# A hybrid state-space block on eight cores: the input projection in one pass over x, with a ring of x blocks, and everything else behind it

## What was changed

u is now made in one pass over x: for each 128 rows of w_in both halves of its columns are multiplied, and eight banks accumulate (4 to 7 for the first half, 0 to 3 for the second). A block of x (256 rows) is not needed after that, so x lies in a ring of four blocks, and a block is loaded when the one four before it has been used. Only the last two row steps are done half by half, so that the first half of u is out early. All of v, the pooling and all sixteen output tiles are multiplied after u; before, v, the pooling and two output tiles came among the matmuls of u, and the turn of the pooled x too. U holds both halves. There are 22 slots in place of 20, and the order of the stream and its slots are new. `lam_table` builds its first 64 powers from the phase table and radii, `own_states` gives four products to TensorE and no longer two sums, and the skip products go to ScalarE. The second half of the GLU is cut by rows first. The last four tiles of w_down are cut by columns, the very last loaded in two halves.

```diff
-    t = [("u", 0, 0), ("rows", 3, 0), ("u", 0, 1), ("v", 0, 0), ("v", 0, 1), ("v", 0, 2), ("v", 0, 3), ("u", 0, 2), ("v", 1, 0), ("v", 1, 1), ("v", 1, 2), ("v", 1, 3), ("u", 0, 3), ("rows", 1, 0), ("pool", 0, 0), ("rows", 2, 0), ("out", 9, 0), ("rows", 0, 0), ("u", 1, 0), ("out", 8, 0), ("u", 1, 1), ("u", 1, 2), ("u", 1, 3), ...]
+    t = [("u", 0, 0), ("u", 1, 0), ("u", 2, 0), ("rows", 3, 0), ("rows", 2, 0), ("u", 3, 0), ("u", 4, 0), ("rows", 1, 0), ("u", 5, 0), ("v", 1, 0), ("rows", 0, 0), ("u", 6, 0), ("u", 7, 0), ("out", 9, 0), ("v", 0, 2), ("v", 1, 2), ("pool", 0, 0), ("v", 0, 1), ("v", 0, 0), ("v", 1, 1), ("v", 0, 3), ("out", 15, 0), ("out", 11, 0), ("v", 1, 3), ("out", 12, 0), ("out", 10, 0), ("glu", 0, 0), ("glu", 1, 0), ...]
...
-    return t + [("down", FB - 1, kt) for kt in range(4)]
+    return t + [("last", FB - 1, q) for q in range(4)]
...
+APART = 14
+U_STEPS = [(kt, half) for kt in range(APART) for half in range(2)] + \
+    [(kt, half) for half in range(2) for kt in range(APART, KT)]
+U_BLOCKS = (3, 2, 0, 1)
...
+RAW_SLOT = [0, 4, 7, 17, 2, 17, 5, 3, 7, 4, 18, 19, 1, 2, 5, 8, 11, 9, 0, 3, 1, 0, 9, 1, 4, 13, 1, 12, 10, 11, 3, 17, 5, 3, 11, 13, 10, 4, 6, 8, 19, 18, 2, 12, 9, 14, 20, 7, 1, 15, 11, 21, 10, 0, 3, 5, 17, 16, 13]
+SLOTS = 22
...
+S_LAM, S_Z, S_H, S_HI, S_B, S_C, S_U, S_LAMT = 6, 7, range(8, 12), range(12, 14), range(14, 16), 16, range(17, 19), 19
...
                     if slot in S_H:
-                        wait_tile(sp, AT["u", 1, (slot - 6) % 4])
...
+                        sp.wait_ge(chunk_used, 2 * (slot - S_H[0] + 4) + 2)
+                    elif slot in S_HI:
+                        wait_tile(sp, V_DONE)
...
+            def load_x(j):
+                if j > 3:
+                    sp.wait_ge(chunk_used, 2 * (j - 4) + 2)
+                sp.dma_start(xs[:, j % 4, 1, :, :], xT[j]).then_inc(x_full[j % 4], 16)
...
+            for n, (kt, half) in enumerate(U_STEPS):
+                tile, at_ = U_TILES[n // 4], 4 * (n % 4)
+                pe.wait_ge(lo_done, kt + 1)
+                pe.wait_ge(h_lo, kt + 1)
+                cols = slice(NW * half, NW * half + NW)
+                w = w_hi[kt % 4][:, cols]
...
+                for i, blk in enumerate(U_BLOCKS):
+                    ts_ = slice(P * blk, P * blk + P)
+                    o = ps[:, blk if half else 4 + blk, :]
+                    mm(o, H[:, kt // 2 % 4, 0, kt % 2, ts_], w, start=kt == 0, stop=False)
+                    mm(o, H[:, kt // 2 % 4, 0, kt % 2, ts_], wl, start=False, stop=False)
+                    ins = mm(o, H[:, kt // 2 % 4, 1, kt % 2, ts_], w, start=False, stop=kt == KT - 1)
+                    if half and i == 3:
+                        ins.then_inc(chunk_used, 1)
...
+                    between(tile, at_ + i)
...
-                nc.vector.tensor_tensor(SS[:, 0, :, :], SS[:, 0, :, :], ZT[:, 0, :, :], sub).then_inc(s_rdy, 1)
...
-                nc.vector.tensor_tensor(SS[:, 1, :, :], SS[:, 1, :, :], ZT[:, 1, :, :], add).then_inc(s_rdy, 1)
...
+            alone(lam_table(1))
+            beside(rotate_in(0), state_in_front(0))
+            join_front(0)
+            alone(own_states(0))
+            beside(phase_table(2), state_in_front(1))
+            alone(lam_table(2))
...
+                if n == TILES - 1:
+                    sp.dma_start(raw[slot][:, 0:2 * NW], src[:, 0:2 * NW]).then_inc(raw_full[slot], 16)
+                    sp.dma_start(raw[slot][:, 2 * NW:TILE], src[:, 2 * NW:TILE]).then_inc(tail_full, 16)
+                    return
```

More of the change, by code:

```diff
@@ L132, in at @@
         return nc.alloc_sbuf_tensor_at(name, shape, dt, offset=base + offset)
[L135 to L145, removed]
+    R_KEEP, R_HI, R_BB, R_CFO, R_CF = 0, 26 * KB, 42 * KB, 54 * KB, 58 * KB
+    R_U, R_LAMT, R_LAM, R_Z = 66 * KB, 82 * KB, 90 * KB, 98 * KB
+    R_SS, R_HA, R_RHO, R_UOWN, R_PH = 106 * KB, 110 * KB, 114 * KB, 116 * KB, 118 * KB
+    R_H, R_RAW, R_TMP = 126 * KB, 158 * KB, 206 * KB
+    raw_at = [R_RAW + 8 * KB * i for i in range(6)] + [R_LAM, R_Z] + [R_H + 8 * KB * i for i in range(4)] + \
+        [R_HI, R_HI + 8 * KB, R_BB, R_BB + 8 * KB, R_CF, R_U, R_U + 8 * KB, R_LAMT]
+    w_hi = [at(f"w_hi{i}", [P, TILE // 2], f32r, R_HI + 4 * KB * i) for i in range(4)]
     top = [R_KEEP]
@@ L184, in emit @@
     ident = cs[:, C_ID:C_ID + P]
[L187 to L192, removed]
+    raw_at += [keep_at["powers"], R_PH]
+    raw = [at(f"raw{i}", [P, TILE], f32, o) for i, o in enumerate(raw_at)]
+    w_lo = [at(f"w_lo{i}", [P, TILE], f32r, o) for i, o in enumerate(raw_at)]
+    H = at("H", [P, 4, 2, 2, SEQ], f32r, R_H)
+    xs = at("xs", [P, 4, 2, 2, SEQ], f32, R_H)
+    U = at("U", [P, 2, 4, NW], f32, R_U)
     U_own = at("U_own", [OWN, NW], f32, R_UOWN)
@@ L345, in emit @@
[L345 to L355, removed]
@@ L367, in emit @@
-        place(AT["glu", 0, 0], 2, ("bu part", 12))
-        place(AT["glu", 1, 0], 0, ("bu part", 13))
+        place(AT["u", 7, 0], 7, ("ut", 0))
+        place(AT["u", 7, 0], 9, ("lamTr", 0))
+        place(AT["u", 7, 0], 11, ("lamTi", 0))
+        place(AT["u", 7, 0], 13, ("bu part", 0))
+        place(AT["u", 7, 0], 13, ("bu part", 1))
+        place(AT["u", 7, 0], 14, ("bu part", 2))
+        place(AT["u", 7, 0], 14, ("bu", 0))
+        place(AT["u", 7, 0], 15, ("Z", 0))
+        place(AT["u", 7, 0], 15, ("xp", 0))
@@ new lines, in emit @@
+        place(AT["u", 7, 0], 15, ("xp", 1))
+        place(AT["u", 7, 0], 15, ("xp", 2))
+        place(AT["u", 7, 0], 15, ("xp", 3))
+        place(AT["u", 7, 0], 15, ("xp", 4))
+        place(AT["u", 7, 0], 15, ("lamTr", 1))
+        place(AT["u", 7, 0], 15, ("xp", 5))
+        place(AT["u", 7, 0], 15, ("xp", 6))
+        place(AT["u", 7, 0], 15, ("xp", 7))
+        place(AT["u", 7, 0], 15, ("v", 0))
+        place(AT["u", 7, 0], 15, ("v", 1))
+        place(AT["u", 7, 0], 15, ("lamTi", 1))
+        place(AT["u", 7, 0], 15, ("v", 2))
@@ new lines, in emit @@
+        place(AT["u", 7, 0], 15, ("Z", 1))
+        place(AT["u", 7, 0], 15, ("v", 3))
+        place(AT["u", 7, 0], 15, ("v", 4))
+        place(AT["u", 7, 0], 15, ("v", 5))
+        place(AT["u", 7, 0], 15, ("v", 6))
+        place(AT["u", 7, 0], 15, ("v", 7))
+        place(AT["u", 7, 0], 15, ("PLt", 0))
+        place(AT["u", 7, 0], 15, ("pool", 0))
+        place(AT["u", 7, 0], 15, ("jpool", 0))
+        place(AT["u", 7, 0], 15, ("bu part", 4))
+        place(AT["u", 7, 0], 15, ("bu part", 5))
@@ new lines, in emit @@
+        place(AT["u", 7, 0], 15, ("bu part", 6))
+        place(AT["u", 7, 0], 15, ("bu", 1))
+        place(AT["out", 10, 0], 1, ("C", 0))
+        place(AT["out", 13, 0], 3, ("ut", 1))
+        place(AT["out", 8, 0], 1, ("lamTr", 2))
+        place(AT["out", 14, 0], 1, ("lamTi", 2))
+        place(AT["out", 9, 0], 1, ("Z", 2))
+        place(AT["out", 9, 0], 1, ("bu part", 8))
+        place(AT["out", 9, 0], 3, ("bu part", 9))
+        place(AT["out", 9, 0], 3, ("bu part", 10))
+        place(AT["out", 9, 0], 3, ("bu", 2))
@@ L369, in emit @@
+        place(AT["out", 12, 0], 3, ("lamTr", 3))
+        place(AT["out", 12, 0], 3, ("lamTi", 3))
+        place(AT["out", 11, 0], 1, ("C", 1))
+        place(AT["out", 11, 0], 1, ("bu part", 12))
+        place(AT["out", 11, 0], 3, ("Z", 3))
+        place(AT["out", 15, 0], 3, ("bu part", 13))
         place(AT["glu", 1, 0], 0, ("bu part", 14))
         place(AT["glu", 1, 0], 1, ("C", 2))
-        place(AT["glu", 1, 0], 2, ("bu", 3))
-        place(AT["glu", 1, 0], 3, ("C", 3))
-        place(AT["glu", 0, 1], 3, ("jglu", 0))
+        place(AT["glu", 1, 0], 3, ("bu", 3))
@@ L380, in emit @@
         aux_order = [j for n in PE_ORDER for s in range(-1, 16) for j in after.get((n, s), ())
-                     if j[0] not in ("bu part", "xp", "v", "pool", "mix")]
+                     if j[0] not in ("bu part", "xp", "v", "pool")]
         aux_count = {j: n + 1 for n, j in enumerate(aux_order)}
@@ L386, in emit @@
             for s in range(-1, 16):
-                if s == 15 or STREAM[n][0] != "u" and s == 3:
+                if s == 3 and STREAM[n][0] != "u":
                     USED_COUNT.setdefault(n, len(USED_COUNT) + 1)
@@ L405, in wait_turn @@
                 eng.wait_ge(free_sem(job), turn[job])
+            elif free_sem(job) is freeB:
+                eng.wait_ge(u_out[0], 1)
+                eng.wait_ge(u_out[1], 1)
+            else:
+                eng.wait_ge(u_out[2], 1)
+                eng.wait_ge(u_out[3], 1)
+                eng.wait_ge(own_out, 1)
         def wait_emptied(eng, job):
@@ L540, in _ @@
                 if n == GFIN_AT:
-                    sp.wait_ge(s_rdy, 2 * ROUNDS)
+                    wait_tile(sp, max(m for m in range(n) if RAW_SLOT[m] == S_PH))
                     for h in range(2):
@@ L652, in small_act @@
                     wait_aux(act, ("ut", r))
-                    if r == 0:
-                        wait_tile(act, AT["pool", 0, 0])
```

(167 more changed lines are left out.)

484 lines of the change are left out of this document (172 added, 312 removed).

## The program it belongs to

```python
def reference(x, ...):                       # x: (1, 512, 2048) float32
    h = rms_norm(x, norm_mix)
    proj = h @ w_in                          # 2048 -> 2048
    u, v = proj[..., :1024], proj[..., 1024:]
    y_ssm = s5_mixer(u, ...)                 # 64 groups of 16 channels, 64 complex states each:
                                             # scan over positions, Re(C s) + D u, gelu, GLU with w_glu
    y_pool = pool_mixer(v, ...)              # trailing means over 2/4/8/16 positions, minus v, w_pool
    x = x + concat([y_ssm, y_pool]) @ w_out  # 2048 -> 2048
    h = rms_norm(x, norm_ffn)
    x = x + (silu(h @ w_gate) * (h @ w_up)) @ w_down   # 2048 -> 5632 -> 2048
    return rms_norm(x, norm_final)
```

## The kernel as it stood

| | before |
|---|---|
| median of 3 runs | 629.0 us (627.1 to 629.95) |
| the profiled execution, its own time | 630.78 us |
| its span on the slowest core | 629.2 us (cores 620.8 to 629.2) |
| TensorE matmul busy | 465.5 us (74%) |
| VectorE busy | 191.4 us (30%) |
| ScalarE busy | 92.1 us (15%) |
| moved by DMA | 190.83 MB, mean 303 GB/s |
| the weight queue's share of the 16 DMA engines | 91.3% |

### Its profile

One profiled execution on the slowest core, in us unless ns is written; L12 is line 12 of the kernel. 1 busy time (PEld: TensorE's weight loads), 2 busy tenths in 40 slices (PEclk: granted clock), 3 DMA queues, 4 the chain that ended last, 5 costly groups with the idle time before them and its releaser, 6 DMA issues.

```text
span 629.2 us, 8643 instructions; the slowest of 8 cores (620.8 to 629.2 us)
## 1 busy us (share of the span) xinstructions
PE 465.5 (74%) x3298; PEld 275.1 (44%) x3298; DVE 191.4 (30%) x515; ACT 92.1 (15%) x154; POOL 3.9 (1%) x8
## 2 busy tenths in 40 slices
PE   5999999989768399999666565666756666666664
PEld 2766777767535145655342333324233242433411
DVE  4887885999997612000000000000000000000001
ACT  3730675112201121000000000000000000000011
POOL 0100000000000000000000000000000000000000
PEclk9999999999997579999999999999899999999998
DMA  8999994169899999999999999999999999999981
GB/s 242 331 308 284 329 265 145 69 193 328 279 318 335 333 327 289 335 338 338 339 339 335 330 339 339 338 341 339 338 326 331 340 339 340 334 336 333 336 299 59
DMA packets 26648, 190.83 MB, mean 303 GB/s; under 512 B 2976, under 2 KB 2976, under 8 KB 3744
## 3 DMA queue, kind: packets, MB, share of 16 engines
q1 hardware_dynamic: 26608, 190.28, 91.3%
HBM read 189.74 MB, written 0.52 MB: 302 GB/s over the span
## 4 chain that ended last, share of the span: by engine, by line
SPq 45%; DVE 15%; DMA 15%; PE 14%; issue 8%; ACT 1%; DVEq 0%; ACTq 0%
SPq L481 45%; DMA raw<-weights 12%; PE ps L1454 7%; DMA xs<-xT 2%; DVE lam_tmp L837 1%; DVE hT L837 1%; PE ps L1477 1%; PE ps L1512 1%; DVE lam L1068 1%; DVE ZT L837 1%; PE ps L1623 1%; DVE lam L837 1%; DVE ph_tmp L837 1%; DVE ZZ L837 1%; PE ps L1624 1%
## 5 line engine op out<-in xcount | busy, mean ns | idle before, releaser
L1454 PE MATMUL ps<-raw,H 128*64 128x256 f32 x1408 | 168.1, 385 | 77.5 <-DMA raw<-weights 77.4
L1454 PEld LDWEIGHTS ps<-raw,H 128*64 128x64 f32 x1408 | 108.8, 137 | 139.7 <-issue 109.6
L1454 PE MATMUL ps<-raw,F 128*64 128x512 f32 x352 | 86.2, 611 | 41.0 <-DMA raw<-weights 41.0
L1345 DVE SCALAR_TENSOR_TENSOR fr<-ps,fin,sl 128x256 f32<-128x256 f32 x11 | 5.3, 484 | 346.0 <-PE ps L1454 346.0
L1454 PEld LDWEIGHTS ps<-raw,F 128*64 128x64 f32 x352 | 25.6, 138 | 90.7 <-issue 90.5
L1623 PE MATMUL ps<-w_hi,H_hi 128*128 128x512 f32 x128 | 53.5, 418 | 4.4 <-DVE w_lo L868 3.3
L1624 PE MATMUL ps<-w_lo,H_hi 128*128 128x512 f32 x128 | 50.1, 391 | 0.0
L1625 PE MATMUL ps<-w_hi,H_lo 128*128 128x512 f32 x128 | 50.1, 391 | 0.0
L700 ACT COPY F<-ps 128x256 f32<-128x256 f32 x11 | 4.1, 373 | 181.7 <-PE ps L1462 181.7
L1623 PEld LDWEIGHTS ps<-w_hi,H_hi 128*128 128x128 f32 x128 | 24.0, 188 | 15.1 <-issue 10.3
L693 ACT ACTIVATE sl<-ps,fin 128x256 f32<-128x256 f32 x11 | 5.2, 474 | 166.6 <-PE ps L1454 166.6
(11 more groups left out here) (162 smaller groups left out, 357.5 us busy)
## 6 DMA issues: line engine op xcount, KB each, us to landing
raw<-weights SPq DMA_DIRECT2D x169, 1024.0 KB, 33.1
xs<-xT SPq DMA_DIRECT2D x4, 1024.0 KB, 15.0
raw<-x_rows SPq DMA_DIRECT2D x4, 1024.0 KB, 13.3
bb<-blocks SPq DMA_DIRECT2D x1, 1536.0 KB, 15.7
near<-x_near SPq DMA_DIRECT2D x1, 640.0 KB, 6.7
c_in<-c_in SPq DMA_DIRECT2D x1, 512.0 KB, 16.5
res_row<-x_own SPq DMA_DIRECT2D x1, 512.0 KB, 9.2
gfin<-norm_final SPq DMA_DIRECT2D x2, 256.0 KB, 8.5
```

Of the source, the lines that this page charges most:

```text
L1454: ins = mm(ps[OWN * h:OWN * h + OWN, bank, at_:at_ + n], stationary, moving[:, n * h:n * h + n], start=first, stop=last)
```

## A guess before measuring

The prediction took transfers to bound the kernel and the large move to be nearly a wash; from 629 us it took 3 us for a stop and 2 us for the tail, added 1 us, giving 625 us, 80% range 612 to 639.

## Measured

New time over old: 1.0148, so slower.

The new kernel takes 639.8 us (median of 4 runs, 638.57 to 655.46) against 629.5 us of the kernel before: ratio 1.0148, 95% interval [1.0104, 1.0193]. It is slower by some 9 us, where 625 us was forecast. (One of its four runs was disturbed; the ratio leaves it out.)

A forecast was written before the change was run, and what follows sets the result against it.

The forecast's parts named there:

- The transfers bound the kernel: Whole kernel: 190 MB must come in, feed-forward tiles at about 338 GB/s; what has moved after the early part sets the end.
- The hole moves forward and ends with u: Weight queue during u: the load for the last x ring block waits until u ends, so the idle time only moves.
- 24 MB are in by then: Loads before the queue stops: 16 tiles and the small inputs, 24 MB, some 80 us of transfer.
- u ends near 112 us: End of u: 88 us of matmuls, 11 us ahead, 4 us of split waits, 9 us for turns and bu products.
- 9.8 MB more by 141.6 us at 330 GB/s, level with before: Refill after u: 9.8 MB more, making 33.8 MB against 34.1 MB before, nearly a wash in transfer time.
- New waits of the in-order queue: Weight queue: two slots wait for the end of v, others for rounds behind u, a few us together.
- the sum: The total of the forecast's terms: 629 - 3 - 2 + 1 = 625 us.
- the strongest way to the other side: Rounds and v behind u stop the queue again around 150 to 210 us: 12 us more, 638 us.
- The stop between 160 and 180 us: Transfers between 160 and 180 us: the earlier kernel's shortfall there may go, saving 3 us.
- The split of the last tiles: Kernel's end: should take 2 us off the 10.3 us between the last transfer's landing and the end of the span.
- Less work on VectorE: VectorE's four rounds: fewer sums, so the gate may start some us sooner, which matters only through the slots.

## Review

### Why the prediction was wrong

**The main cause.** The new kernel is 9 us slower (ratio 1.0148) because all of v is multiplied behind u and no longer among its matmuls, so that the weight queue cannot refill at full rate when u has ended. The 128 matmuls of v ran from 35 to 62 us before and run from 127 to 147 us now (means over the cores). Until they run, their tiles hold the slots, and a queue that loads in order stands still. At 160 us the new kernel has 37.2 MB in against 40.3 MB, at 300 us 82.4 against 85.8 MB, and 3.0 MB at 337 GB/s are 9.0 us. Moving v moved the time both ways. With seven small jobs put between u and v, the last v matmul came 5 to 7 us later, and the kernel took 639.2 us on a chip where the kernel before took 622.4 (ratio 1.0270): transfers began 8 us sooner behind u and then stood still again for 16 us. With v made to start 7 us sooner (the turn ahead of it cut to a quarter, and three v tiles loaded before the tile that blocks the queue) the ratio fell to 1.0092; on the same chip the cut turn without the tiles gave 1.0153, and on another the tiles without the cut turn 1.0123. What TensorE does behind v, for the later rounds on VectorE too, moved with v in these runs. But from 160 to 300 us the runs moved nearly the same bytes (45.4 to 46.0 MB), so the differences were made before, where the queue waits for the end of u and for v. That putting v back among the matmuls of u would win all of the 9 us is argued from the bytes; no run shows it.

**The transfers bound the kernel, and the end is set by what is in after the early part.** Right. From 240 to 600 us no core's DMA is idle in either kernel, and the bytes at 240 us order the kernels that shared a chip as their times do.

**The hole moves forward and ends with u; 24 MB are in by then; u ends near 112 us.** Right: 24.1 MB at 100 and at 110 us (mean), and one wait of 42.5 us that ended with u's last matmul. u ended at 114.7 us on the slowest core, its last matmul starting at 112.7 us on the mean.

**From there, 9.8 MB more by 141.6 us at 330 GB/s, level with before.** This is the step that failed. At 140 us the new kernel had 31.7 MB in and the kernel before 34.2 (means); from the slices of the page the slowest core had 31.6 MB at 143 us, where I had 33.8 at 141.6. I refilled the slots at full rate, as if they were free. Had that held, at 337 GB/s from 112.7 us, 40.1 MB would have been in at 160 us, as many as the 40.3 before (an estimate from these figures); 37.2 MB were, and the 2.9 MB are 8.5 us. At the end of u five tiles could be loaded, 15.5 us of transfer at 338 GB/s; the sixth needs the slot of a v tile, which is multiplied only at 130.8 us, behind the Z product and the pooled turn. Behind these five the queue went at the pace of v: DMA was 74, 79 and 61% busy in the three windows of 5 us from 130 us on.

**New waits of the in-order queue take a few us together (the sum had 1 us for them).** Too small. On the slowest core DMA idled 11.6 us between 130 and 210 us, worked out from the shares of the windows of 5 us in which it was idle by more than a few per cent (4.3 us from 130 to 145, then 1.5, 0.4, 2.4 and 3.1). The kernel before idled 4.1 us there, 7.5 us less. I had put that as the strongest way to the other side: a second stop between 150 and 210 us, from the rounds and v behind u, 12 us more, 638 us. The time came out near that, but half of the idle time lay before 155 us, where the queue waited for v and where the sum had the full rate. The order of loads and the use of each slot, which give this, were in the diff.

**The stop between 160 and 180 us goes (3 us).** It did (DMA 98% busy there, mean over the cores, against 87%), but as the transfers stopped elsewhere it was no gain.

**The split of the last tiles takes 2 us off the 10.3 us from the last landing to the end.** Not so by this measure: on the slowest core it is 11.7 us now, and 10.5 us with the old end put back alone. The ratio of that run was 1.0174 in place of 1.0148, 1.6 us for the new end, but the intervals overlap. A saving is not shown, and neither is a loss.

**Less work on VectorE lets the gate start sooner.** It fell by 13.5 us, but the feed-forward layer starts at 252.6 us in place of 244.6 on the slowest core (mean over the cores 245.0 in place of 241.3), as all four rounds now end behind u: the first is done 3 us sooner than before, the second, whose inputs are multiplied behind v, 7.5 us later, and the last 6.4 us later (means).

What stays open: how much of the 0.9% that are left when v comes 7 us sooner is v, which still runs 80 us later than before, and how much is what stands behind it. In that run the last round is done at 212.1 us, as early as in the kernel before (213.0 us, on another chip), so the rounds are a poor candidate. A kernel with v among the matmuls of the one-pass u was not tried: u holds all eight banks, and the pooled x lies where the high parts of the weights are.

### What to carry to other kernels

In a kernel that transfers bound, moving an idle hole of the queue forward is a wash only if the refill behind it finds free slots. So count not when the queue may go on but how many tiles it can then load before one must have been used, and when that use comes; moving work behind a long stage moves the release of its slots with it. Loading a tile earlier helped here only where its use came earlier too: three tiles (3.2 MB) loaded earlier left 0.6 MB and nothing beyond noise by themselves, and 3.8 us when the jobs ahead of their use had been cut; cutting the jobs without loading the tiles earlier gave nothing.

### What the runs showed of the hardware

TensorE's clock fell where it worked through a chain of small jobs with waits between them. In the run with the seven jobs behind u it was busy 2.9 of 5 us from 105 to 110 us and 2.7 of 5 us from 110 to 115 us, and the granted clock was 0.50 from 110 to 120 us, its lower level of 1.2 GHz. The Z product then took 3.68 us where it takes 2.08 us in the new kernel. In the new kernel itself TensorE was busy 1.0 of 5 us from 125 to 130 us, waiting for the first v tile, and the clock was 0.50 in the next 5 us, the first of v.

The last transfers of the slowest core are faster than those of the steady part. Windows of the new kernel's core 6:

```profile
610.00:615.00 5.00, 4.63 (x14) 1.77 (x16) 0.00 (x0) 0.00 (x0) 0.00 (x0) 0.66 1.01 367
615.00:620.00 5.00, 4.89 (x22) 1.26 (x18) 0.00 (x0) 1.86 (x3) 0.00 (x0) 1.00 1.01 427
```

427 GB/s against 337 in the steady part, and 407 and 379 GB/s from 615 to 620 us on cores 0 and 5, which are late too. At that time the DMA of three cores (1, 4 and 7) is only 17, 31 and 6% busy, each counted from its own start, as their loads end. So a late core seems to get back some of what it is behind; on core 3, just as late, the rate stays at 333 GB/s, and no run isolates the cause.

Matmuls with 512 columns show a length of 0.39 us but start 0.23 us apart. The Trainium skill, Perfetto Trace Analysis, section "Tensor Engine Instruction (MATMUL, LD_WEIGHTS)", says that TensorE's end times in a profile are worked out and not observed. The trace agrees in that the lengths overlap: 384 such matmuls sum to 154.2 us in the page of the new kernel's profile, and u ran from 13.2 to 114.7 us, small jobs included. The starts are what to count.
